# One-hot units of a mixture-of-experts slot table, made two units ahead of the products that add them

## The diff under test

VectorE makes units 0 and 1 in the job `eid`, and unit u + 2 in the job of unit u; ScalarE makes its gate values at the same places. The gates of a block are computed inside `one_hots`. The order of the job list, TensorE's program and GpSimd's program are as before.

```diff
+            def gate_values(u):
+                act.wait_ge(hot_ready, u + 1)
+                act.wait_ge(gates_ready, 2 * (u // 2) + 2)
+                for q in range(4):
+                    s = 4 * u + q
+                    A(hot_val[u % 2][:, q, 1, :], hot_tile[u % 2][:, q, :], ACT.Identity,
+                      scale=gate_hi[:, s:s + 1].bitcast(F32))
+                    ins = A(hot_val[u % 2][:, q, 2, :], hot_tile[u % 2][:, q, :], ACT.Identity,
+                            scale=gate_lo[:, s:s + 1])
+                ins.then_inc(hot_gate, 1)
...
+                elif kind == "eid":
+                    for u in range(2):
+                        gate_values(u)
                 elif kind == "tb":
-                    u = j[1]
-                    act.wait_ge(hot_ready, u + 1)
-                    act.wait_ge(gates_ready, 2 * (u // 2) + 2)
-                    for q in range(4):
...
-                    ins.then_inc(hot_gate, 1)
+                    if j[1] + 2 < 2 * TT:
+                        gate_values(j[1] + 2)
...
                 at = slice(4 * u, 4 * u + 4)
+                if u % 2 == 0:
+                    gates_of_slots(u // 2)
                 if u == 0:
                     dve.wait_ge(iota_ready, 1)
...
                 elif kind == "eid":
                     expert_table(n, pb)
+                    for u in range(2):
+                        one_hots(u)
                 elif kind == "tb":
                     u = j[1]
-                    if u % 2 == 0:
-                        gates_of_slots(u // 2)
-                    one_hots(u)
+                    if u + 2 < 2 * TT:
+                        one_hots(u + 2)
                     if u == 2 * TT - 1:
                         slot_table()
```

## What the kernel has to compute

```python
scores = sigmoid(h @ w_router)
_, idx = top_k(where(expert_mask, scores + router_bias, -inf), 8)
sel = take_along_axis(scores, idx, axis=1)
gates = sel / sum(sel, axis=1, keepdims=True) * 2.5
...
slot_tok = full((n_slots,), T).at[dest].set(flat_tok[order])
slot_w = zeros((n_slots,)).at[dest].set(flat_w[order])
...
ffn = swiglu(h2, w_s_gate, w_s_up, w_s_down) + routed_experts(...)
```

## Baseline

| | |
|---|---|
| time, median of 3 runs | 2523.99 us (2521.72 to 2533.01) |
| profiled execution | 2527.71 us, span 2525.9 us |
| TensorE busy over the span | 2308.5 us (91%) |
| VectorE busy | 1792.7 us (71%) |
| ScalarE busy | 1378.7 us (55%) |
| GpSimd busy | 944.9 us (37%) |

### Its profile

The page is one execution under the profiler, slowest core; times in us unless marked ns, Lnnn a source line. Parts: engine busy times, 40 slices in busy tenths (PEclk is TensorE's granted clock), DMA queues, the critical chain, the costliest instruction groups (busy, mean ns, idle before and its releaser), DMA issues.

```text
span 2525.9 us, 35206 instructions
## 1 busy us (share of the span) xinstructions
PE 2308.5 (91%) x10492; PEld 1757.7 (70%) x10492; DVE 1792.7 (71%) x2007; ACT 1378.7 (55%) x1846; POOL 944.9 (37%) x563
## 2 busy tenths in 40 slices
PE   2899999788999989986589999999999999999998
PEld 2787776444566656753358888877888888888886
DVE  7215665789423233582389999999999999999997
ACT  4214443588411012113347777877777777777775
POOL 1000000377301001102226556656556555555554
PEclk9899998899999999987789999999999999999999
DMA  7021101000333333130058886698887735533343
GB/s 266 17 67 34 43 26 50 13 1 1 104 92 88 104 109 138 43 120 13 9 210 283 282 261 185 187 308 295 258 254 250 228 94 167 180 100 117 101 132 120
DMA packets 136655, 337.88 MB, mean 134 GB/s; under 512 B 28176, under 2 KB 75280, under 8 KB 113808
## 3 DMA queue, kind: packets, MB, share of 16 engines
q1 hardware_dynamic: 98720, 265.63, 29.7%
q0 software_dynamic: 36720, 67.22, 11.9%
q10 hardware_dynamic: 1152, 4.19, 0.4%
HBM read 541.91 MB, written 77.59 MB: 245 GB/s over the span
## 4 chain that ended last, share of the span: by engine, by line
PE 73%; DVE 10%; ACT 7%; issue 6%; DMA 3%; POOL 1%; SPq 0%; DVEq 0%; POOLq 0%; ACTq 0%
PE ps L660 68%; PE ps L880 4%; ACT tmp L955 3%; DMA gate_up<-in_w_e_up 1%; DVE gate_up_parts L1558 1%; DMA region<-in_w_ada 1%; ACT region L955 1%; ACT one_hot_values L955 1%; PE ps L898 1%; DVE tmp L1325 1%; DVE rows_low L1823 1%; DVE gate_parts L1605 1%; DVE down_low L1810 0%; DMA region<-in_w_out 0%; POOL keep_low L1915 0%
## 5 line engine op out<-in xcount | busy, mean ns | idle before, releaser
L660 PE MATMUL ps<-gate_up_parts,rows_high 128*128 128x512 f32 x2032 | 642.7, 398 | 14.3 <-DVE rows_low L1823 14.3
L1558 DVE TENSOR_TENSOR gate_up_parts<-gate_up,gate_up_parts 128x2048 fp32r<-128x2048 f32 x256 | 583.7, 2320 | 3.6 <-ACT gate_up_parts L1026 3.6
L1026 ACT CAST gate_up_parts<-gate_up 128x2048 fp32r<-128x2048 f32 x256 | 476.5, 1913 | 19.6 <-PE ps L660 12.4
L660 PEld LDWEIGHTS ps<-gate_up_parts,rows_high 128*128 128x128 f32 x2032 | 375.2, 190 | 90.1 <-issue 13.3
L660 PE MATMUL ps<-region 128*128 128x512 f32 (+10 forms) x1392 | 371.8, 483 | 33.2 <-ACT region L955 14.9
L660 PE MATMUL ps<-gate_up_parts,rows_low 128*128 128x512 f32 x1016 | 400.1, 394 | 0.0
L1975 POOL DMA_INDIRECT out_rows<-region,tmp x127 | 267.0, 2102 | 204.7 <-issue 85.6
L1986 POOL TENSOR_TENSOR down_low<-region,down_high 128x1024 fp32r<-128x1024 f32 x127 | 312.0, 2457 | 7.2 <-issue 3.1
L660 PEld LDWEIGHTS ps<-region 128*128 128x128 f32 (+3 forms) x1392 | 156.1, 176 | 211.4 <-issue 158.1
L1964 POOL DMA_INDIRECT region<-h_rows,tmp x128 | 140.0, 1094 | 329.1 <-PE ps L880 263.2
L1041 ACT CAST down_high<-region 128x1024 fp32r<-128x1024 f32 x254 | 253.7, 1050 | 0.0
(11 more groups left out here) (287 smaller groups left out, 3949.7 us busy)
## 6 DMA issues: line engine op xcount, KB each, us to landing
gate_up<-in_w_e_gate SPq DMA_DIRECT2D x128, 1024.0 KB
gate_up<-in_w_e_up SPq DMA_DIRECT2D x128, 1024.0 KB
region<-in_w_e_down SPq DMA_DIRECT2D x127, 1024.0 KB
region<-in_w_in SPq DMA_DIRECT2D x36, 512.0 KB, 4.2
region<-in_w_ada SPq DMA_DIRECT2D x64, 256.0 KB, 2.7
region<-in_w_ada SPq DMA_DIRECT2D x4, 2048.0 KB, 16.2
region<-in_x SPq DMA_DIRECT2D x16, 512.0 KB, 13.8
region<-in_w_in SPq DMA_DIRECT2D x2, 2048.0 KB, 22.1
```

The lines of the kernel that those rows point to most:

```text
L660: return pe.matmul(o, l, r, start=start, stop=stop, skip_group_check=skip)
L1026: act.copy(gu_hi[b][:, :, ks, :], e_gu[b][:, :, ks, :]).then_inc(w_hi, 1)
L1558: dve.tensor_tensor(gu_lo[b][:, :, ks, :], e_gu[b][:, :, ks, :], gu_hi[b][:, :, ks, :].bitcast(F32), ALU.subtract).then_inc(w_lo, 1)
```

## Timing with the edit

The edit saved 2.7% of the run time.

The changed kernel takes 2455.12 us (median of 3 runs, 2454.02 to 2466.52), against 2523.99 us before: a ratio of 0.9732, with a 95% interval of 0.9675 to 0.9789. That is 68.9 us less, and 0.9 us under the lower end of the predicted range of 2456 to 2480 us.

What follows compares the result with a forecast made beforehand. The prediction took TensorE's waits for table units, 1131 to 1262 us, as the limit: about 45 us of waits plus 15 us from a better clock make 60 us, so 2464 us, range 2456 to 2480.

Steps and rivals of the forecast that it cites:

- The waits: TensorE, 1131 to 1262 us: of 52.5 us waiting for table units, about 45 us go.
- the first and the last pair of units: Table units: these two keep a wait, about 3.5 us left of 7.7 and 3 to 4 us left of 8.4.
- a close fit behind an up group: Behind an up group: chain ends about 9.3 us after it, against about 8.6 us of TensorE work; nearly no wait left.
- one chain: Long waits follow VectorE's product after an up group, block gates, one-hots, then 4.48 us of 15 scalings on ScalarE.
- The clock: Shared expert's groups and table pairs on TensorE: without waits the clock rises, saving together about 15 us.
- Five groups: Shared expert's groups on TensorE without waits ahead of them: about 1.5 us saved each through the better clock.
- What follows moves whole: Shared expert's output products, then expert loop: same work, loads released by the same events, so all moves forward whole.
- The 2476 us that the prediction gave for the waits alone: Whole kernel's time if only the waits go, with no better clock: 2476 us.
- The way to no gain: VectorE: products and gates stay ahead of one-hots, second units late, clock low; 2522 us (same 0.02, slower 0.01).

## Looking back

### Why the prediction was right, and where its sizes were off

**Main cause.** The kernel became 68.9 us faster because TensorE stopped waiting for the units of the slot table, which now are made while it runs the shared expert's products. In the stretch where the table is built, its idle time fell from 52.5 to 8.4 us (44.1 us), and its busy time for the same products from 78.2 to 59.4 us (18.8 us), because the waits had also lowered its clock (granted 0.78 of full speed before, 0.96 after). Together that is 62.9 us of the stretch's 130.7.

**The waits: right.** A group is here the shared expert's gate or up products of one half, and a pair the two table units behind it. The prediction said that about 45 of 52.5 us would go, and that only the first and the last pair of units would keep a wait. Measured: 44.1 us went; those two pairs keep 4.1 and 3.5 us, and 0.7 us is left elsewhere. The step that called it a close fit behind an up group (9.3 us of chain against 8.6 us of TensorE work) was right too: against 9.3 us of chain TensorE had 8.9 us of work, and two second units there waited 0.35 and 0.36 us.

**Whose waits they were.** The prediction named one chain, which starts on VectorE when an up group has ended, and counted the waits behind gate groups with it without a reason. There were two. With VectorE's half of the change alone (one-hots and gates made ahead, ScalarE's scalings in their old place) the kernel took 2489.16 us, and the waits behind the gate groups (3.06 and about 1.3 us each) stayed. With ScalarE's half alone it took 2502.42 us, and just these went (13.4 us). In the old order ScalarE's scalings stood in its queue behind the emptying of the gate group's bank, VectorE's one-hots behind the product of the up group. Each half shortened the stretch by itself, by 37.4 and 22.0 us; the sum, 59.4, is nearly the whole's 62.9. The small rest lies mostly in the last pair, which with VectorE's half alone waited 7.2 us, behind a store in ScalarE's queue, and 3.5 us with both.

**The clock: right in kind, 15 us forecast where 18.8 were measured.** This is the term that was mis-sized. Five groups were taken to save 1.5 us each, 7.5 us, and the pairs the rest. From the trace's rows (a group that a pair follows at once is taken up to the pair's start, as the rows overlap), those five saved 9.0 us: 1.4 to 1.5 us behind a pair that had waited 3.06 and 1.40 us, 2.3 to 2.4 us behind one that had waited 7.08 and 0.60. The first group and the short group of the first output products had been put at nothing, and saved 1.8 us each; the pairs saved 6.3 us. A pair and a group without a wait take 8.3 us from start to start, where 8.6 had been reckoned. That the clock is the reason was tested: with the order as before and the waits filled with 47 spare products, the kernel's own products in the stretch took 61.0 us (101.4 busy less 40.4 of spare work) at a clock of 0.99, and the kernel got faster by 16.1 us although it did more. The Trainium skill (TensorE: Matmul & The Clock Gate, Loop structure matters more than you think) says that the loop nest determines whether matmuls stay warm, and gives as its bad case a loop in which a long wait for a DMA stands ahead of every matmul. This case agrees, here for waits for other engines, with a granted clock of 0.78 with the waits and 0.96 without.

**What follows moves whole: right.** From the finished table to the end of the span it took 1263.8 us before and 1261.1 after, so nothing was given back there. In the traces of the three other runs this part took 1261.1 to 1270.1 us, so its length is sure to some 9 us only.

**The sum.** 60 us were forecast, 62.9 measured in the stretch and 68.9 between the medians; 2464 us was predicted, 2455.12 measured, and the likeliest range (2456 to 2480) ended 0.9 us too high. The 6.0 us outside the stretch aren't explained by the change. Eight runs of the kernel before, made later, spread from 2521.54 to 2531.66 us. In the two traces 5.8 us of difference sit in a block of 114 matmuls some 740 us ahead of the stretch (24.61 against 18.81 us, at a granted clock of 0.66 against 1.00 around it) in code that the change leaves alone; with the old order and the spare products it took 18.82 us, so the order of the units does not set it. The 2476 us that the prediction gave for the waits alone are a slip: 2523.99 less 45 is 2479. So the range, 24 us wide, was set too high by a term that was sized low, and left little room for a scatter of 10 us or more between runs of one kernel. Whether any part of the 6.0 us belongs to the change stays open, as the interval of the ratio is wider than that (2442 to 2471 us by it).

**The way to no gain** (the second unit of each pair still late, the clock still low, 2522 us) didn't come: that lateness is there, but it is 0.35 us.

### What to carry to other kernels

When an engine waits for many small pieces, look at what stands ahead of each maker's piece in that maker's own queue: here two queues held units back, each behind a different kind of group, and half the change gave 37 or 24 us where the whole gave 69. Count such waits on TensorE twice, once as idle time and once as the slower products behind them; the second was worth 43% of the first here (18.8 of 44.1 us). A row whose releaser the trace can't name can be named by a run in which one suspect is moved.

### What the runs showed that was not expected

Short waits cost clock as well. In the run with VectorE's half alone, TensorE waited 3.06 us and then, after a unit of 0.94 us, 1.40 us, and the group behind took 8.99 us; the next group, with no wait ahead, took 7.03. The busy times of these two pieces, with a clock of 0.73 and of 1.00:

```profile
1148.00:1157.80 9.80, 9.80 (x20) 4.98 (x21) 1.29 (x2) 4.83 (x16) 3.12 (x2) 0.73 0.01 3
1157.90:1166.60 8.70, 8.70 (x26) 4.33 (x24) 7.94 (x14) 0.00 (x0) 3.73 (x2) 1.00 0.00 0
```

TensorE's weight loads in the first piece show the step between the two levels of the clock, 1.2 and 2.4 GHz, inside the group:

```profile
1151.95 0.34 PEld L660 LDWEIGHTS ps<-region 128*128 128x128 f32 x1 [0.52 <-issue]
1152.80 0.34 PEld L660 LDWEIGHTS ps<-region 128*128 128x128 f32 x1 [0.52 <-issue]
1153.50 0.19 PEld L660 LDWEIGHTS ps<-region 128*128 128x128 f32 x1 [0.36 <-issue]
1153.93 0.19 PEld L660 LDWEIGHTS ps<-region 128*128 128x128 f32 x1 [0.24 <-issue]
```

A weight load starts every 0.86 us at first (0.34 + 0.52) and every 0.43 us from 1153.5 us on. So 4.5 us of waiting cost about 2 us more in the group behind it. How long the waits were does not tell what they cost there. In the run with ScalarE's half alone, groups behind waits of 7.08 and 0.60 us took 8.06 to 8.27 us, less than the 8.86 to 8.99 us behind the shorter waits. In the kernel before it was the other way round: 8.80 to 9.06 us behind 7.1 and 0.6 us, and 7.82 to 7.95 us behind 3.06 and 1.40 us.

And spare products in the waits of a starved TensorE gained 16.1 us by themselves, with nothing on which the kernel waited made earlier.
